# First block's attention: a pair's divisions ahead of the following pair's scores, mask added for two heads at a time

## The diff under test

On VectorE and ScalarE, in each step, item z of the preceding pair is divided ahead of the scores of item z of the new pair; before, it was divided behind them. On VectorE the mask, added to the bias of all 8 heads in one instruction of 48 x 64 elements a partition, is added in four instructions of 12 x 64: the first where the whole one stood, the others at the end of the steps with the first query tile of head pairs 0, 1 and 2. The scores wait for the mask of their own pair of heads.

```diff
 # ScalarE, step(j)
                     for z in range(2):
+                        if 0 <= j - 1 < len(steps):
+                            divide(2 * j - 2 + z)
                         if j < len(steps):
                             scores(2 * j + z)
-                        if 0 <= j - 1 < len(steps):
-                            divide(2 * j - 2 + z)
 # VectorE, mixer(l)
+                def masked(hp):
+
+                    w.wait_ge(*LD["bb"].at(("bb", l)))
+                    b = BB[:, 2 * hp:2 * hp + 2].rearrange("p h i c -> p (h i) c")
+                    e.tensor_tensor(b, b, cs("colmask").unsqueeze(1).to_broadcast([128, 12, 64]), ALU.add).then_inc(
+                        *V.up(("bb", l, hp)))
+
                 for g in MIX_ORDER[:3]:
                     project(lambda t: evac(g, t), tts[g], g != MIX_ORDER[0])
                     if g == 1:
-                        w.wait_ge(*LD["bb"].at(("bb", l)))
-                        e.tensor_tensor(BB.rearrange("p h i c -> p (h i) c"), BB.rearrange("p h i c -> p (h i) c"),
-                                        cs("colmask").unsqueeze(1).to_broadcast([128, 48, 64]), ALU.add).then_inc(
-                            *V.up(("bb", l)))
+                        masked(0)
 # VectorE, scores(n)
-                        w.wait_ge(*V.at(("bb", l)))
+                        w.wait_ge(*V.at(("bb", l, h // 2)))
 # VectorE, step(j)
                     for z in range(2):
+                        if 0 <= j - 1 < len(steps):
+                            divide(2 * j - 2 + z)
                         if j < len(steps):
                             scores(2 * j + z)
-                        if 0 <= j - 1 < len(steps):
-                            divide(2 * j - 2 + z)
+                    if j < len(steps) and steps[j][1] == 0 and steps[j][0] < 3:
+                        masked(steps[j][0] + 1)
```

## The program it belongs to

```python
s_loc = jnp.einsum('brqhd,brkchd->bhrqkc', q, k_blk) * scale
s_loc = jnp.where(col_valid[:, None, :], s_loc + bias, NEG_INF)    # bias from rpb, col_valid: the mask
s_ctx = jnp.einsum('brqhd,bkhd->bhrqk', q, kc) * scale
scores = jnp.concatenate([s_loc.reshape(...), s_ctx], axis=-1)
p = jax.nn.softmax(scores, axis=-1)
o = jnp.einsum('bhrqk,brkchd->brqhd', p_loc, v_blk) + jnp.einsum('bhrqk,bkhd->brqhd', p_ctx, vc)

def context_attention(q, k, v):        # first layer only
    sc = jnp.einsum('bqhd,bkhd->bhqk', q, k) * dh ** -0.5
    p = jax.nn.softmax(sc, axis=-1)
    return jnp.einsum('bhqk,bkhd->bqhd', p, v)
```

## Baseline

| | |
|---|---|
| time, median of 3 runs | 2558.64 us (2558.37 to 2558.85) |
| profiled execution: its own time | 2556.15 us |
| profiled execution: span | 2554.1 us |
| TensorE (PE) busy | 2443.9 us, 96% |
| VectorE (DVE) busy | 1497.5 us, 59% |
| ScalarE (ACT) busy | 1018.1 us, 40% |
| mask added to `BB` (L2122) | twice, 3.36 us each, starting at 512.7 and 1456.9 us |
| row maximum of the first block's attention (L2145), first and last start | 517.6 and 1497.4 us |

### Profiler output for the unedited kernel

How to read it: one execution, slowest core, us unless ns; L and a number is a source line. 1 busy time by engine, 2 the same in 40 slices (tenths; PEclk the granted TensorE clock), 3 DMA queues, 4 the chain that set the end, 5 groups by cost and what they waited for, 6 DMA issues and landing times.

```text
span 2554.1 us, 31166 instructions
## 1 busy us (share of the span) xinstructions
PE 2443.9 (96%) x13136; PEld 2073.4 (81%) x13136; DVE 1497.5 (59%) x2144; ACT 1018.1 (40%) x1428; POOL 73.0 (3%) x82
## 2 busy tenths in 40 slices
PE   4999999989999999999999989998999999888998
PEld 2888888857888888888888759987888899776997
DVE  5678496364778496443365555455466545575544
ACT  3312225364412224322225364344555434455443
POOL 0000001200000000000000200000000000000000
PEclk7999999999999999999999999999999999999999
DMA  7465363411556353444362615555544455433553
GB/s 277 141 185 189 127 208 106 136 50 33 165 182 198 132 192 121 149 132 148 108 222 75 144 57 185 183 179 174 181 130 151 132 182 183 152 128 101 182 182 140
DMA packets 239676, 385.83 MB, mean 151 GB/s; under 512 B 8048, under 2 KB 147440, under 8 KB 239472
## 3 DMA queue, kind: packets, MB, share of 16 engines
q1 hardware_dynamic: 236176, 372.43, 44.5%
q0 software_dynamic: 3360, 11.40, 2.1%
HBM read 382.71 MB, written 2.99 MB: 151 GB/s over the span
## 4 chain that ended last, share of the span: by engine, by line
PE 87%; DVE 6%; ACT 3%; DMA 2%; issue 1%; SPq 0%; POOL 0%; DVEq 0%; ACTq 0%
PE ps L522 27%; PE ps L524 27%; PE ps L523 27%; DVE wlo L1810 2%; ACT whi L1203 1%; PE ps L574 1%; PE ps L588 1%; DVE small L2145 1%; DMA arena<-in_w_mod 1%; DMA arena<-rpbs 1%; PE ps L824 1%; PE ps L934 0%; PE ps L960 0%; PE ps L919 0%; DVE Hlo L1963 0%
## 5 line engine op out<-in xcount | busy, mean ns | idle before, releaser
L1810 DVE TENSOR_TENSOR wlo<-raw,whi 128x2048 fp32r<-128x2048 f32 x279 | 637.2, 2284 | 640.6 <-ACT whi L1203 640.3
L1203 ACT ACTIVATE whi<-raw 128x2048 fp32r<-128x2048 f32 x279 | 532.6, 1909 | 1149.0 <-PE ps L524 860.9
L522 PE MATMUL ps<-wlo,Hhi 128*128 128x512 f32 (+1 forms) x1888 | 709.7, 376 | 23.0 <-DVE Hlo L1963 18.6
L524 PE MATMUL ps<-whi,Hhi 128*128 128x512 f32 (+1 forms) x1888 | 699.3, 370 | 0.0
L523 PE MATMUL ps<-whi,Hlo 128*128 128x512 f32 (+1 forms) x1888 | 698.8, 370 | 0.0
L522 PE MATMUL ps<-Hlo,whi 128*128 128x512 f32 (+1 forms) x1896 | 641.5, 338 | 0.0
L524 PE MATMUL ps<-Hhi,whi 128*128 128x512 f32 (+1 forms) x1896 | 638.9, 337 | 0.0
L523 PE MATMUL ps<-Hhi,wlo 128*128 128x512 f32 (+1 forms) x1896 | 638.3, 337 | 0.0
L522 PEld LDWEIGHTS ps<-wlo,Hhi 128*128 128x128 f32 x1888 | 360.2, 191 | 89.3 <-DVE Hlo L1963 20.8
L524 PEld LDWEIGHTS ps<-whi,Hhi 128*128 128x128 f32 x1888 | 359.9, 191 | 60.2
L523 PEld LDWEIGHTS ps<-whi,Hlo 128*128 128x128 f32 x1888 | 360.6, 191 | 56.7
(11 more groups left out here) (254 smaller groups left out, 1476.1 us busy)
## 6 DMA issues: line engine op xcount, KB each, us to landing
raw<-in_w_ffn_gate_up SPq DMA_DIRECT2D x88, 1024.0 KB, 5.1
raw<-in_w_mod SPq DMA_DIRECT2D x65, 1024.0 KB, 5.1
raw<-in_w_ffn_down SPq DMA_DIRECT2D x44, 1024.0 KB, 4.9
raw<-in_ffn_w_in SPq DMA_DIRECT2D x44, 1024.0 KB, 5.0
raw<-in_attn_w_in SPq DMA_DIRECT2D x36, 1024.0 KB, 5.1
raw<-in_ffn_w_out SPq DMA_DIRECT2D x22, 1024.0 KB, 4.9
raw<-in_w_in SPq DMA_DIRECT2D x16, 1024.0 KB, 5.0
raw<-in_mlstm_w_in SPq DMA_DIRECT2D x12, 1024.0 KB, 5.2
```

The lines of the kernel that those rows point to most:

```text
L522: e.matmul(o, L[0], R[1], start=start, stop=False)
L524: return e.matmul(o, L[0], R[0], start=False, stop=stop)
L1203: e.activation(hi_of(n), slot(n), ACT.Copy).then_inc(*A.up(("hi", n)))
L1810: e.tensor_tensor(lo_of(n), slot(n), hi_of(n).bitcast(F32), ALU.subtract).then_inc(*V.up(("lo", n)))
```

## Measured

The kernel needs nearly the same time, 0.35% less.

| | before | changed |
|---|---|---|
| time, median of 6 runs each | 2559.39 us (2558.37 to 2560.90) | 2550.20 us (2547.97 to 2553.61) |
| ratio | | 0.9965, 95% interval 0.9952 to 0.9978 |
| span of the profiled execution | 2554.1 us | 2547.5 us |
| first layer, from its first scores matmul to the first matmul of the output projection | 79.59 us | 77.15 us |
| second layer, from its first scores matmul to its last group of value matmuls | 47.79 us | 43.40 us |

The kernel is faster by 9.2 us; the interval allows 5.6 to 12.3 us. In the two profiles the attention became shorter by 2.4 + 4.4 = 6.8 us. What lies between the two stretches took 861.79 us before and 861.78 us after. The rest of the span's difference lies outside of the two stretches: the attention starts 1.6 us sooner, and what follows it takes 1.8 us longer.

A forecast was written before the change was run, and what follows sets the result against it. The prediction took TensorE, waiting in the attention for ScalarE's divisions ahead of its transposes, as the bound. First layer 4 us, second layer 3 us and clock 1 us sum to 8 us: 2551 us, range 2545 to 2557.5.

The forecast's parts named there:

- The limit: Attention: TensorE is short of work, waiting for ScalarE's divisions before transposes, 8.3 us in the first layer, 10.7 in the second.
- The mechanism and its size: Each pair's divisions move forward by one item's scores on VectorE; each TensorE wait shortens by at most about 1.4 us.
- the wait of 1.09 us before the second transposes: First layer, one step: this TensorE wait of 1.09 us would vanish.
- First layer, forecast 4 us: First layer's attention: seven waits, some shorter than 1.4 us, give back about 4 us of 8.3.
- Second layer, forecast 3 us: Second layer's attention: five waits give at most 7 us; VectorE is busy, so only the second half gains, 3 us.
- The mask, forecast no net gain: Second layer: first scores start 2.5 us sooner, but three pieces of about 0.84 us return in the busy stretch.
- The clock, forecast 1 us: TensorE's granted clock, 0.73 in the second layer's worst stretch, may give back 1 us.
- The way to the other side: VectorE, held by unfinished exponentials, starts scores 0.3 us late in 24 pairs: about 2566 us; slower by over 0.2%: 0.06.

## Looking back

### Why the prediction was right, and where a term was off

The main cause: TensorE's transposes of a pair waited for the pair's second division, and that division stood behind the scores of both items of the next pair. Moved ahead of the second item's scores, on VectorE and ScalarE together, it gives the whole gain. With the order of both divisions changed and the mask left whole the kernel took 2550.9 us against 2559.7 us; with only the second division moved it took 2549.0 us against 2560.0 us; with only the first moved, 2558.2 us, which cannot be told from no change. The changed kernel took 2550.2 us against 2559.4 us. In one step of the first layer a pair's second transposes started 6.51 us after a weight's cut on VectorE, in the kernel before and with the first division alone moved; in the changed kernel it was 5.13 us, and with the second alone moved the pair's transposes ran as one group from 4.97 us on.

- **The limit.** The prediction said that TensorE was short of work in the attention because it waited for ScalarE's divisions, 8.3 us in the first layer and 10.7 us in the second. That was right; one wait of 1.1 us in the first layer, which the profile puts down to a reciprocal, belongs to them too. These waits fell from 9.4 and 10.7 us to 4.6 and 7.2 us.
- **The mechanism and its size.** It said that the second division would wait for one item's scores instead of two, that TensorE needs both divisions, and that a wait could fall by at most about 1.4 us. In one step of the first layer the two waits of a pair fell by 1.43 us together, from 4.25 to 2.82 us. One step missed: the wait of 1.09 us before the second transposes was to vanish. It grew to 1.73 us, while the wait before the first fell from 3.16 to 1.09 us. The saving was right, its place was not.
- **Both engines.** Each engine works through its own list in order. In the kernel before, in that step, ScalarE had the row sums of the pair to be divided ready at 566.12 us, and VectorE took the first reciprocal at 570.38 us, behind a weight's cut and an item's scores. The Trainium skill, page "PSUM — Partial Sum Buffer", section "Engine vs sequencer instructions", calls these engines' queues strictly first in, first out; the trace agrees. So neither engine's order does it alone: with VectorE's changed alone the kernel took 2560.8 us, with ScalarE's alone 2556.5 us, where ScalarE's divisions waited 11.3 us for reciprocals, against 2.0 us in the changed kernel.
- **First layer, forecast 4 us, from seven waits of which each would be at most 1.4 us shorter.** Its stretch fell by 2.4 us in the profiles: the term was 1.6 us too large. TensorE's idle time there did fall by 3.5 us, but its busy time grew by 1.05 us, at a granted clock of 0.93 instead of 0.96. In the kernel with the same order and the mask whole the clock stayed at 0.96; there the idle time fell by 2.2 us and the stretch by 2.4 us as well.
- **Second layer, forecast 3 us, in its second half only.** It fell by 4.4 us: 3.8 us of idle time and 0.6 us of busy time. The place was right: up to the end of the second weight cut, 20.9 us into the stretch before and 20.4 us after, VectorE was full and only 0.5 us was gained; behind it 3.9 us. The size was 1.4 us too small.
- **The mask, forecast no net gain.** Split alone, it gave a ratio of 0.9994 (0.9986 to 1.0003); beside the new order the kernel took 2550.2 us with the split and 2550.9 us without. The first exponential of the second layer does start 2.2 us sooner, measured from the first scores matmul, but two of the other three pieces come back in the 20 us where VectorE is busy for 9.8 of every 10 us. The Trainium skill, page "Perfetto Trace Analysis", section "Optimizing Scalar/DVE Operations", says that breaking up instructions may finish work sooner where these engines are not saturated but leave other engines idle; in the second layer that condition is not met, and the run shows no gain.
- **The clock, forecast 1 us.** This step failed. TensorE's granted clock in the two stretches, a mix of its two levels of 1.2 and 2.4 GHz, went from 0.96 and 0.90 to 0.93 and 0.89, and in the 10 us of the second layer where it is lowest from 0.73 to 0.66; TensorE's busy time in both stretches together rose by 0.5 us. The gain is idle time, not clock.
- **The way to the other side** was that VectorE would be held by exponentials not yet done, for 0.3 us in each of 24 pairs. In the changed kernel it waited 0.2 us for one, once.

The forecast was 8 us and the medians differ by 9.2 us. The profiles show 6.8 us in the attention, where the two layers' terms add up to 7 us; that sum is close by luck, since one term was too large by about as much as the other was too small. Of the 2.4 us between 9.2 and 6.8 us, 2.3 us come from which executions were profiled: that of the kernel before took 2556.15 us, 3.2 us under its median, that of the changed kernel 2549.26 us, 0.9 us under its own.

### What to carry to other kernels

Where two engines pass a job to and fro (row sum, reciprocal, division), ask at each hand-over what stands in front of it in the engine's own list, and move it on both engines; here VectorE's order alone gave nothing measurable and ScalarE's alone 3.3 of 8.8 us. If the consumer needs both halves of a pair, only the later half counts. Work taken off the front of an engine that is full gave nothing measurable here, since most of it came back a few microseconds later on the same engine.

### What the runs showed of the hardware

- A piece of the mask with a quarter of the elements took 0.949 us where a quarter of the whole is 3.356 / 4 = 0.839 us. Four pieces take 4 x 0.949 - 3.356 = 0.44 us more than the whole, 0.15 us for each of the three further instructions. By these durations the mask costs VectorE 7.6 us in eight instructions instead of 6.7 us in two.
- The granted clock of a stretch need not show in its length: the first layer took 77.15 us at a mean of 0.93 and 77.17 us at 0.96, in two kernels with the same order of divisions. TensorE was busy for 69.83 us at 0.93 and 68.58 us at 0.96, and idle for 7.3 and 8.6 us.
- The kernel before spread over 2555.3 to 2562.6 us, not far below the gain, so a difference of 2 us between the times of two single executions says nothing. The stretches of single profiles spread too: in the kernel before and the three kernels that showed no change the first layer took 79.6 to 81.0 us and the second 44.8 to 50.9 us.
